# Prompt attention of a hybrid decoder step: slots of 512 keys taken two at a time

### Which function is being tuned?

```python
def prompt_attention(q, k, v, qi, wi, kidx):
    ...
    def block(i):
        ...
        sel = indexer_select(qi_b, wi_b, kidx, q_pos, k_sel)
        return sparse_attend(q_b, gather_rows(k, sel), gather_rows(v, sel), sel, q_pos)

def layer(x, norm_gain, w_in, conv_w, w_up_conv, w_up_attn, w_out, conv_prev, attend):
    xn = rmsnorm(x, norm_gain)
    h = jnp.einsum('btd,dn->btn', xn, w_in)
    cb, cc, cu, cz, q, k, v, az, iq, ik, iw, gc, ga = split_cols(h)
    ...
    y_attn = attend(q, k, v, qi, wi, ki) * jax.nn.silu(az)
    m = (jax.nn.sigmoid(gc) * jnp.einsum('btc,cd->btd', y_conv, w_up_conv)
         + jax.nn.sigmoid(ga) * jnp.einsum('bta,ad->btd', y_attn, w_up_attn))
    x = x + jnp.einsum('btd,de->bte', m, w_out)
```

### What does the change do?

Within a head group, slots are taken in groups of two (the last may be one). For a group TensorE transposes the first two parts of 256 keys, computes filler, transposes the other two, computes filler, makes the scores of the next group's slots, and weighs all parts of this one. VectorE biases both slots and then makes the search steps of both. Four buffers hold transposed probabilities instead of two; they lie in the space of the rectified scores (`relu`). The filler is divided over groups, with other constants in `shares`, and `spread` divides a group's own between three places; the filler ahead of a head group's first transposes falls away. In the queue of transfers, the store of a finished tile's output takes its place by 3, no longer 4, filler shares per slot of indexer scores. The numbers and shapes of the products stay as they are.

```diff
--- before.py
+++ after.py
@@ -510,6 +510,7 @@
         self.idx = [key_chunks((T + 1) * P) if 2 <= T < NT else [] for T in tiles]
         self.att = [key_chunks(T * P) if 1 <= T <= NT else [] for T in tiles]
         self.subs = [key_chunks(T * P, 256) if 1 <= T <= NT else [] for T in tiles]
+        self.groups = [[range(n, min(n + 2, len(x))) for n in range(0, len(x), 2)] for x in self.att]
         self.loads, self.items = [], []
         done = 0
         for T in tiles:
@@ -552,16 +553,17 @@
         slots = G * len(self.att[T])
         steps = 31 * (700 + 1.04 * L) / slots if self.idx[T] and slots else 0
         for g in range(G):
-            for _, width in self.att[T]:
-                vector = 300 + 2.1 * width + steps
-                tensor = 1.7 * width + 400 + (width / P * 540 + 200 if g else 0)
+            for group in self.groups[T]:
+                width = sum(self.att[T][ch][1] for ch in group)
+                vector = (300 + steps) * len(group) + 2.1 * width
+                tensor = 1.7 * width + 200 + (width / P * 470 + 200 if g else 0)
                 wide.append(max(vector - tensor, 300))
-        wide += [400] * len(self.att[T])
+        wide += [400] * len(self.groups[T])
         wide.append(max(3000 + 7 * L - 840 * L / P, 1000) if self.idx[T] else 1000)
         if T == NT:
 
-            chunks = len(self.att[T])
-            wide = [1] * chunks + ([1] + [0] * (chunks - 1)) * G + [0]
+            count = len(self.groups[T])
+            wide = [1] * count + ([1] + [0] * (count - 1)) * G + [0]
         total = len(self.items[T]) * KC
         edges = [round(total * sum(wide[:n]) / sum(wide)) for n in range(len(wide) + 1)]
         return [edges[n + 1] - edges[n] for n in range(len(wide))]
@@ -586,7 +588,7 @@
         acc, hits, w_rest, rest, attT = c.work, c.hits, c.w_rest, c.rest, c.attT
         relu = m.sb("relu", [P, 2, 2, 512])
         bias = m.sb("bias", [P, S])
-        probT = m.sb("probT", [P, 2, NKV, 2, P])
+        probT = relu[:].rearrange("p s h k -> p (s h k)").rearrange("p (s v u q) -> p s v u q", s=4, v=NKV, u=2)
         inverse = m.sb("inverse", [P, G, P])
         search = c.small[:, 0:8]
         search_bits = search.bitcast(I32)[:, 5:7]
@@ -638,6 +640,15 @@
                 between = min(count - early, max(1, left - early)) if count > early else 0
                 return early, between, count - early - between
 
+            def spread(self, count, turned):
+
+                left = min(count, -self.n % KC or KC)
+                if turned <= 2:
+                    return left, 0, count - left
+                first = left if left <= 4 else min(count, 3)
+                left = min(count - first, -(self.n + first) % KC)
+                return first, left, count - first - left
+
         with m.round() as block:
 
             @block.sync
@@ -660,7 +671,7 @@
 
                 for T in range(NT + 2):
                     items = plan.items[T]
-                    out_at = min(len(items), sum(plan.fill[T][0:4 * len(plan.idx[T])]) // KC + 1) if items else 0
+                    out_at = min(len(items), sum(plan.fill[T][0:3 * len(plan.idx[T])]) // KC + 1) if items else 0
                     for at in range(len(items) + 1):
                         if at == out_at and T >= 2:
                             sp.wait_ge(normalised, T - 1)
@@ -715,13 +726,13 @@
                         weigh = plan.weighs0[T] + g * len(plan.subs[T]) + s
                         n = plan.subs[T][s][1] // P
                         act.wait_ge(turned, entry + 1)
-                        if weigh >= 2:
-                            act.wait_ge(weighted, weigh - 1)
-                        nc.scalar.activation(probT[:, weigh % 2, :, 0:n], ps_p[:, entry % 2, :, 0:n], ACT.Copy
+                        if weigh >= 4:
+                            act.wait_ge(weighted, weigh - 3)
+                        nc.scalar.activation(probT[:, weigh % 4, :, 0:n], ps_p[:, entry % 2, :, 0:n], ACT.Copy
                                              ).then_inc(turned_kept, 1)
 
-                    def subs_of(ch):
-                        return [s for s in range(len(plan.subs[T])) if s // 2 == ch]
+                    def subs_of(group):
+                        return [s for s in range(len(plan.subs[T])) if s // 2 in group]
 
                     if T > NT:
                         keep_inverse()
@@ -741,16 +752,18 @@
                         keep_rest(second)
                     before = len(plan.att[T])
                     for g in range(G + 1 if before else 0):
-                        for ch in range(before):
-                            early, first, second = fill.split(next(slots), g > 0 and ch == 0)
-                            if T == NT and g == 0 and ch == 1:
+                        for n, group in enumerate(plan.groups[T]):
+                            parts = subs_of(group) if g else []
+                            first, second, third = fill.spread(next(slots), len(parts))
+                            if T == NT and g == 0 and n == 1:
                                 keep_inverse()
-                            keep_rest(early)
-                            if g:
-                                for s in subs_of(ch):
-                                    keep_turned(g - 1, s)
+                            for s in parts[0:2]:
+                                keep_turned(g - 1, s)
                             keep_rest(first)
+                            for s in parts[2:4]:
+                                keep_turned(g - 1, s)
                             keep_rest(second)
+                            keep_rest(third)
                         if g < G:
                             pair = (T - 1) * G + g
                             act.wait_ge(maxed, pair + 1)
@@ -797,32 +810,35 @@
                     slots = G * before
                     for g in range(G if before else 0):
                         pair = (T - 1) * G + g
-                        for ch, (k0, width) in enumerate(plan.att[T]):
-                            slot = g * before + ch
-                            score = plan.scores0[T] + slot
-                            bank = (plan.ring0[T] + 4 * now + slot) % 2
-                            dve.wait_ge(multiplied, score + 1)
-                            if ch == 0 and pair:
-                                dve.wait_ge(maxed, pair)
-                            if ch == 0 and pair >= 2:
-                                dve.wait_ge(turned, plan.turns0[T] + (T >= 2) + (g - 1) * len(plan.subs[T]) if g >= 2 else
-                                            plan.turns0[T] - (1 - g) * len(plan.subs[T - 1]))
-                            for kv in range(NKV):
-                                if ch:
-                                    dve.wait_ge(biased, 2 * score - 1 + kv)
-                                nc.vector.tensor_tensor_reduce(
-                                    out=prob[:, pair % 2, kv, k0:k0 + width], in0=ps_s[:, bank, kv, 0:width],
-                                    in1=bias[:, k0:k0 + width], scale=1.0,
-                                    scalar=chunk_max[:, kv, ch - 1:ch] if ch else -3.0e38, op0=ALU.add, op1=ALU.max,
-                                    accum_out=chunk_max[:, kv, ch:ch + 1]).then_inc(biased, 1)
-                            if ch == before - 1:
-                                dve.wait_ge(biased, 2 * (score + 1))
-                                nc.vector.tensor_tensor(negmax[:, T % 2, g, :], chunk_max[:, :, ch], c.neg_slope[:, g, :],
-                                                        ALU.mult).then_inc(maxed, 1)
+                        for group in plan.groups[T]:
+                            for ch in group:
+                                k0, width = plan.att[T][ch]
+                                slot = g * before + ch
+                                score = plan.scores0[T] + slot
+                                bank = (plan.ring0[T] + 4 * now + slot) % 2
+                                dve.wait_ge(multiplied, score + 1)
+                                if ch == 0 and pair:
+                                    dve.wait_ge(maxed, pair)
+                                if ch == 0 and pair >= 2:
+                                    dve.wait_ge(turned, plan.turns0[T] + (T >= 2) + (g - 1) * len(plan.subs[T]) if g >= 2 else
+                                                plan.turns0[T] - (1 - g) * len(plan.subs[T - 1]))
+                                for kv in range(NKV):
+                                    if ch:
+                                        dve.wait_ge(biased, 2 * score - 1 + kv)
+                                    nc.vector.tensor_tensor_reduce(
+                                        out=prob[:, pair % 2, kv, k0:k0 + width], in0=ps_s[:, bank, kv, 0:width],
+                                        in1=bias[:, k0:k0 + width], scale=1.0,
```

(46 more changed lines are left out.)

### What does the profiler show before the change?

The page is one execution under the profiler, slowest core; times in us unless marked ns, Lnnn a source line. Parts: engine busy times, 40 slices in busy tenths (PEclk is TensorE's granted clock), DMA queues, the critical chain, the costliest instruction groups (busy, mean ns, idle before and its releaser), DMA issues. The chain is left out here.

```text
span 2824.9 us, 31203 instructions
## 1 busy us (share of the span) xinstructions
PE 2636.3 (93%) x11618; PEld 1449.9 (51%) x11618; DVE 1928.2 (68%) x3926; ACT 831.6 (29%) x1365; POOL 49.9 (2%) x66
## 2 busy tenths in 40 slices
PE   7999999999999999999999988989999769999988
PEld 5634444444544445454545544544555446676653
DVE  4307899996887989897989999228994014454442
ACT  4222233322333232323242422422121442321210
POOL 0000000000000000000000000010000200000000
PEclk9999999999999999999999999999999889999999
DMA  7211111111111111110101100042324849453309
GB/s 207 56 23 48 44 50 34 35 48 35 37 38 37 45 28 43 31 44 27 47 23 36 34 30 21 17 157 83 109 102 123 243 169 313 165 170 105 131 30 31
DMA packets 212151, 215.31 MB, mean 76 GB/s; under 512 B 76192, under 2 KB 198688, under 8 KB 208352
## 3 DMA queue, kind: packets, MB, share of 16 engines
q1 hardware_dynamic: 204384, 153.13, 19.6%
q0 software_dynamic: 7072, 60.18, 6.9%
q10 hardware_dynamic: 544, 0.00, 0.0%
HBM read 157.56 MB, written 55.72 MB: 76 GB/s over the span
## 5 line engine op out<-in xcount | busy, mean ns | idle before, releaser
L859 PE MATMUL attn_ps_r<-xnT,early 128*128 128x424 f32 (+2 forms) x2544 | 1022.3, 542 | 29.5 <-ACT early L701 18.3
L859 PEld LDWEIGHTS attn_ps_r<-xnT,early 128*128 128x128 f32 x2544 | 456.6, 191 | 454.2 <-issue 444.8
L115 DVE TENSOR_SCALAR_CACHE_REDUCE early<-early 128x384 uint8<-128x384 f32 (+13 forms) x462 | 681.8, 1476 | 11.5
L720 ACT ACTIVATE attn_probT<-attn_ps_p 128x512 f32<-128x512 f32 (+1 forms) x288 | 151.5, 571 | 412.5 <-PE attn_ps_p L904 412.2
L1164 PE MATMUL samp_ps_r<-xnT,early 128*128 128x424 f32 (+1 forms) x720 | 260.5, 525 | 6.3 <-PEq L89 6.2
L1722 PE MATMUL merge_ps_y<-merge_w_out,merge_merged 128*128 128x512 f32 (+1 forms) x544 | 235.0, 592 | 1.2 <-DVE merge_merged L1851 1.2
L1164 PEld LDWEIGHTS samp_ps_r<-xnT,early 128*128 128x128 f32 x720 | 138.3, 193 | 126.2 <-issue 125.2
L780 DVE SCALAR_TENSOR_TENSOR early<-attn_relu,early 128x512 f32<-128x512 f32 (+3 forms) x266 | 182.1, 685 | 30.2 <-ACT attn_relu L737 2.5
L701 ACT ACTIVATE early<-attn_ps_r 128x424 f32<-128x424 f32 (+1 forms) x135 | 70.5, 522 | 444.8 <-PE attn_ps_r L859 443.2
L889 PE MATMUL attn_ps_s<-kT,qT 64*128 64x512 f32 (+3 forms) x640 | 160.4, 582 | 33.3 <-DVE early L813 27.6
L918 PEld LDWEIGHTS attn_ps_o<-attn_probT,v 128*64 128x64 f32 x2176 | 118.9, 140 | 101.0 <-issue 58.5
(11 more groups left out here) (240 smaller groups left out, 2296.6 us busy)
## 6 DMA issues: line engine op xcount, KB each, us to landing
rest_t<-early SPq DMA_DIRECT2D x144, 212.0 KB, 2.0
early<-in_w_in SPq DMA_DIRECT2D x102, 256.0 KB, 3.4
early<-in_x_prompt SPq DMA_DIRECT2D x16, 512.0 KB, 3.9
merge_x<-in_x_prompt SPq DMA_DIRECT2D x8, 1024.0 KB, 5.1
out_y_prompt<-merge_y POOLq DMA_DIRECT2D x16, 512.0 KB, 4.7
rest_t<-early SPq DMA_DIRECT2D x36, 208.0 KB, 2.1
merge_ga<-rest_t SPq DMA_DIRECT2D x7, 1024.0 KB, 10.8
merge_gc<-rest_t SPq DMA_DIRECT2D x7, 1024.0 KB, 9.2
```

The source lines that it names most:

```text
L115: self.v.done(self.nc.vector.tensor_scalar(self.hits, self.x, limit, None, op, ALU.add, accum_out=self.count))
L720: nc.scalar.activation(probT[:, weigh % 2, :, 0:n], ps_p[:, entry % 2, :, 0:n], ACT.Copy).then_inc(turned_kept, 1)
L859: ins = nc.tensor.matmul(ps_r[:, 0:width], w_rest[:, n % 2, k, :], c.xnT[:, k, t0:t0 + width], start=(k == 0), stop=(k == KC - 1))
```

### How fast was the old version?

| what | value |
|---|---|
| time, median of 3 runs | 2823.1 us (2822.14 to 2827.76) |
| span of the profiled execution | 2824.9 us |
| TensorE busy | 2636.3 us, 93% |
| VectorE busy | 1928.2 us, 68% |
| ScalarE busy | 831.6 us, 29% |
| filler matmuls of this stage (L859) | 1022.3 us busy |
| scores (L889), transposes (L904), values (L918) | 160.4, 153.5, 159.4 us busy |

### What was predicted before the run?

TensorE was taken to set the pace in attention. 64 fewer switches of each kind at 0.46 us, 29 us in all, against 3 us of new waits, led to a forecast of 2797 us, range 2779 to 2813.

### Did it help?

The kernel now needs 0.86% more time.

The changed kernel takes 2851.1 us (median of 4 runs, 2846.09 to 2853.23) against 2824.9 us before (median of 4 runs as well): a ratio of 1.0086, 95% interval 1.0073 to 1.0099. It is slower by about 26 us; 2797 us was forecast.

The account below looks back on a forecast made before the run.

Parts of the forecast that it names:

- the term for new waits: Attention on TensorE: three kinds of small new waits stand against the saving, 3 us for them together.
- third transposes behind the copies of the first: Attention on TensorE: transposes of the third part wait for copies of the first; within 3 us for three waits.
- the filler ahead of the first transposes gone: Head group's start on TensorE: no filler ahead of its first transposes, a small wait within 3 us for three.
- two banks needed at once for scores: Attention on TensorE: scores of two slots need both banks free, a small wait within 3 us for three.
- the full clock: Attention, 1300 to 1600 us: TensorE computes for 293.36 of 300.00 us at full clock, back to back.
- The gain: Attention on TensorE: 160 slots become 96 groups, 64 times 0.46 us of switches disappear, 29 us in all.
- 10 us (64 times 0.16): Attention on TensorE: one switch to values, 0.16 us without the overlap, disappears 64 times.
- 13 us (64 times 0.2): Attention on TensorE: one switch to scores, about 0.2 us, disappears 64 times.
- Slack of VectorE: Attention: VectorE waited 76.3 us for the next tile's indexer scores, slack a faster TensorE can use; these waits shrink.
- The prediction's own way to a slower end: Attention: waits cost 0.5 us in each of 96 groups, VectorE stalls once more per tile; about 2840 us, chance 0.06.
- 26 us forecast net: Attention on TensorE: 29 us saved on changes of kind of product, less 3 us for new waits.

### Why was the prediction wrong?

- **Main cause.** Filler is matmuls of a projection that later stages need; TensorE computes it between the products of attention, in items of 8 matmuls into one PSUM bank that ScalarE then copies out. The change took away the filler that stood ahead of a head group's first transposes, and TensorE then waited for the exponential. ScalarE takes its work in program order, and the exponential stands behind the copy of the filler that TensorE computes meanwhile: in tile 13 the maximum was there at 1376.8 us and the exponential began at 1391.15 us, when TensorE had one filler matmul left. In the trace TensorE's waits for the exponential grew from 13.7 to 38.5 us. With that filler put back in the changed kernel it took 2813.1 instead of 2851.1 us; with the exponential alone moved ahead of the copies in ScalarE's order it took 2819.6 us, and tiles 13 and 14, which had lost most (162.5 and 162.2 us for 150.0 and 152.0), then took 149.2 and 152.0 us. With the filler taken from the kernel before and nothing else changed, that took 2847.3 instead of 2825.4 us; the wait was as large there (41.3 us), but mostly in other tiles.
- **The step that failed** is the term for new waits. The prediction counted three against its gain (third transposes behind the copies of the first, the filler ahead of the first transposes gone, two banks needed at once for scores) and took 3 us for them together, with no row behind it. TensorE's idle time in the prompt's attention grew by 38 us. Two of the three were indeed small: 2.5 us for the copies, and waits for a bank of scores did not grow (25.1 for 27.6 us). With the filler gone came 24.8 us more of waits for the exponential. Another 18.2 us came with the filler's bank (16.5 for copies of filler to be stored, 1.7 for copies to the queries), and the other waits came down by about 5 us in all, the 2.5 us included. A row could have given the first: in the kernel before, too, the exponential of 1664 keys lasts 1.67 us in each of two halves, 3.3 us in all, and its timeline shows ScalarE starting it right after the copy that ends the filler (copy at 1382.14, exponential at 1382.56 us). So at each start of a head group up to 3.3 us must be covered by something on TensorE, and the filler ahead was that something.
- **The second wait** was not foreseen. A group of two slots has about twice the filler of a slot, but fewer places to break it: in head group 0, where nothing is transposed, the scores break it once for two slots. Where 8 matmuls of one item are followed at once by the next item, TensorE waits 0.7 us for the one bank to be copied: 50 times for 29. With these runs broken by scores or values, in addition to the filler put back, the kernel took 2802.9 us, 10.2 us less.
- **The clock had no term.** The forecast took the full clock that it read in one stretch. Summed from 60 us to the end of the prompt's attention, the time lost to a granted clock under 1.00 (the length of each stretch times one minus its granted clock) is 18.1 us before and 29.1 us after, 11 us more. Counted only while TensorE computed, it is 15.6 and 26.5 us, the same difference.
- **The gain was sized about rightly, in part by luck.** 29 us were forecast from the price of changing from one kind of product to another. In the prompt's attention TensorE computed 12.3 us less, and with the 11 us of clock that makes some 23 us. In the two kernels whose waits for the exponential had gone (filler put back, or the exponential moved ahead) the same reckoning gives 29 us, counting the clock while TensorE computed; why the changed kernel shows 6 us less, with the same program on TensorE as the second of them, was not isolated. The parts came out otherwise than the sum: values took 17.8 us less where 10 us (64 times 0.16) were forecast, scores 6.4 us less where 13 us (64 times 0.2) were. One reason is a count: runs of values went from 160 to 96, but runs of scores from 144 to 96, 48 fewer and not 64, since the kernel before already made the first two slots' scores of each tile in a row. The page "TensorEngine Tiling (Array Packing)" of the Trainium skill says under Key Properties that changing the tiling mode drains TensorE. By that rule each change between full, 64-row and 64-column products costs time, and the trace agrees that it does: two slots' scores in a row take 1.99 us, two single ones 2.26 us.
- **The account**, for the prompt's attention: about 23 us less for changes of kind, 11 us more for the clock and 38 us more of idle time give the 26 us by which it ended later. The idle time and the time computed are read apart; the split of the latter into changes of kind and clock is an estimate. The stages behind took 3.5 us less, so that the profiled spans differ by 22.3 us. For the kernel with the exponential moved ahead the profiled span is 27.2 us shorter than with the change: waits for the exponential fell by 25.2 us and others grew by about 8 us, the clock gave back some 5 us, and about 6 us more of computing time fell away, as said above; the rest came behind the stage, 2 us the other way.
- **Slack of VectorE** was no way out. The forecast had its 76 us of waits for the next tile's indexer scores shrink; they were 77.7 us after. With the filler put back and its runs broken they did shrink, to 55.8 us, so the forecast had the right direction for a TensorE that gets ahead. VectorE waited longer for scores of attention, 53.5 for 46.6 us. The prediction's own way to a slower end, 0.5 us of waits in each of 96 groups and a VectorE that stalls once more per tile, at about 2840 us and a chance of 0.06 (the waits alone, in place of the 3 us, make 2842 us), came near with its first half (38 us are 0.4 us a group); of the second nothing shows as a cause, since VectorE's program stayed as it was when ScalarE's order alone brought 31.5 us back.
- With both waits mended, pairs of slots are worth 22.6 us over the kernel before (2802.85 for 2825.42 us), against 26 us forecast net. That time lies within the range that was given for the change as it stood. TensorE computed 24.6 us less in the prompt's attention than in the kernel before and stood idle about as long (104.4 for 103.7 us), and the clock took 5 us more. What keeps the last few microseconds was not isolated beyond that; the trace of this kernel also shows 11.4 us in which TensorE waits for VectorE's reciprocal at a tile's end, a wait that the kernel before does not list. The other parts of the change (transposed probabilities in the space of the rectified scores, the place of the store in the queue, the new shares) stayed in all three mended kernels and were not tried alone.

### What carries over to other kernels?

Before filler is moved, find what each piece of it covers: look at the consumer just behind it, and in the producing engine's own program at what stands ahead of the result that the consumer needs. An engine that works in order and copies out filler can hold a ready, urgent result behind a copy that is not urgent, and on the other engine this shows as a wait for the urgent one; moving the exponential in its program was worth 31.5 us here. When work is taken in larger groups, there are fewer places between groups, so whatever needed such places (a single bank that must be copied before its next use) should be counted anew.

### What did the runs show of the hardware?

A short row of waits cost more than its own length. In the changed kernel TensorE stood idle 0.71, 0.71 and 1.16 us within 5 us, and the granted clock in the 3.9 us behind them was 0.56, that is, mostly the lower of its two levels (1.2 of 2.4 GHz), although TensorE was busy for all of those 3.9 us. Three filler matmuls, two instructions each, took 4.00 us there and 2.30 us at full clock 16 us earlier: 1.7 us lost, over and above 2.6 us of waits.

```profile
1379.12 2.30 PE L875 MATMUL attn_ps_r<-xnT,early 128*128 128x424 f32 x6
...
1395.34 4.00 PE L875 MATMUL attn_ps_r<-xnT,early 128*128 128x424 f32 x6
```

The page "TensorE: Matmul & The Clock Gate" of the Trainium skill says, in Part 1: The HAM clock gate, that a gate passes half or all of the pulses depending on how busy TensorE has been recently; the trace agrees, with 1.00 ahead of the waits, 0.56 behind them, and 1.00 again after a busy stretch. With the waits for the exponential gone from this tile by ScalarE's order alone, its granted clock was 1.00 throughout, where it had been 0.97:

```profile
1308.09:1470.63 162.54, 149.45 (x697) 80.29 (x696) 134.75 (x244) 50.36 (x76) 0.00 (x0) 0.97 0.10 32
1302.58:1451.75 149.17, 142.86 (x697) 77.45 (x697) 134.75 (x244) 50.15 (x76) 0.00 (x0) 1.00 0.11 35
```

Over the prompt's attention the changed kernel lost 29.1 us to the clock, the one with ScalarE's order changed 24.1 us, and the kernel before 18.1 us. Not every wait brings it on, nor does less waiting always help: with the filler put back the idle time was 28 us shorter than in the changed kernel, and the loss was 32.7 us, of which 25.5 us fell in time in which TensorE computed (26.5 us in the changed kernel). No run here shows which waits decide it.
